# Joining two directions' VectorE steps and moving adaLN tiles among the heads of a gated-recurrence layer

## The chip, the cores and the metric

One Trainium2 chip, 8 cores. Each core computes a share of the output tokens (64 of 512 rows of the latent stream) and reads the weights itself. The metric is the device time in microseconds of the slowest core. Median of the runs shown of the kernel before: 1112.56 us (1112.24 to 1112.89).

## The reference, cut to what matters

One layer over 512 latent and 256 context tokens of width 2048, float32:

```python
sh1, sc1, g1, sh2, sc2, g2 = split(silu(c) @ w_ada + b_ada, 6)
h = modulate(rms_norm(x, norm1_gain), sh1, sc1)            # and the same for ctx with c_ctx
cols = split(h @ w_in, ...)                                # u, v | q, i, f_fwd, f_bwd, g
a = gmlp_group(u, v, w_s, b_s, v_gain)                     # 8 heads of 128
f = lb + (1 - lb) * sigmoid(z); k = 1 - f                  # 8 heads, two directions
# per head and direction, chunked: state = decay * state + k^T v;  o = q * state
y = rms_norm(o_fwd + flip(o_bwd)) * silu(g)                # heads 0-3 raster order, 4-7 column order
x = x + g1 * (concat(a, y) @ w_out)
x = x + g2 * (relu(modulate(rms_norm(x), sh2, sc2) @ w_ff1) ** 2 @ w_ff2)
out = rms_norm(x, final_gain)
```

The adaLN product `silu(c) @ w_ada` is needed in two parts: shift and scale 1 ahead of everything, the other four (g1, sh2, sc2, g2) only from the first residual on.

## The kernel before, in words

**Transfers.** SyncE issues all weight transfers on one queue, in the order of its program (lines 454 to 544). A transfer moves 512 KB, 128 x 1024 floats. What it loads comes in units (ring of 6 "raw" slots, `RAW1`) and in adaLN tiles (3 slots, `ADA_SLOTS`).

**Units.** `stream_order` (lines 88 to 104) writes out the order by hand: units 0 to 11 hold two heads' gates in pairs, units 12 to 119 are mixed of "own" units (q, v, g, u columns of the core's own tokens, line 1320, eight to a group), "ada" units (a part of adaLN that TensorE multiplies, line 1358) and 20 gate units, at 25, 31, 38, 43, 48, 53, 58, 63, 68, 73, 78, 82, 86, 90, 94, 99, 103, 107, 110 and 113. Units 120 to 135 hold the values and are walked through in passes. Behind them come 288 ring units (32 of the output projection, 128 and 128 of the MLP) in a second ring of 42 slots (`RING2`): 12 slots that are free early (hi, raw, keys, and ada once all tiles are multiplied), 24 "h" slots that come free in four groups of six as the second values pass advances (`mixed_tokens`, `wait_slot`), and the rest behind it.

**A gate unit** is loaded, split by ScalarE into a rounded part (`hi`, line 584) and by GpSimd into the rest (`lo`, line 552, two halves), and multiplied by TensorE at eight k steps (lines 1442 to 1444). TensorE waits for the first half of `lo` (`wait_unit`, line 1234).

**A head** on VectorE: `prep_raster` (heads 0 to 3, line 935) or `prep_column` (heads 4 to 7, line 975), then levels i: `meet` (line 1020) copies the keys and queries of a level, `grow` (line 1046) multiplies them by decays, `merge` (line 1077, its copies at 1092 and 1095) takes level i-1's scores out of TensorE's bank. TensorE's `scores(h, i)` (line 1330) waits for `level_ready` and for the merge before. `STEP_AT[h]` says at which unit and k step each score and the last product ("far") stand: head 2 at (43, 7), (48, 1), (48, 3), (48, 5), (48, 7), (53, 1), (53, 3) and (53, 5), head 3 at (58, 4), (58, 6), (63, 0), (63, 2), (63, 4), (63, 6), (68, 0) and (68, 2), for instance.

**adaLN tiles.** 104 tiles of 128 x 1024 are multiplied with a row and summed by VectorE (line 894). `ADA_PLAN` gives the place of each in VectorE's program by a table: so many ahead of a head ("before"), behind its preparation ("prep"), behind each level's merge, and at its end. Per head these are 15, 8, 7, 9, 11, 9, 11, 22, and 12 stand behind the heads. `ADA_UNIT[m]` is the unit during which tile m is due. SyncE issues tile m behind the load of unit `ADA_UNIT[m] + 2`, and `load_ada` (line 499) first waits until tile m-3 is multiplied:

```python
def load_ada(m):
    if m >= ADA_SLOTS:
        sp.wait_ge(ada_summed, m - ADA_SLOTS + 1)
    sp.dma_start(ada_w[:, m % ADA_SLOTS], w_adat[m])...
```

72 tiles are loaded by unit 119, 32 among the loads of the values passes, by `PASSES` (line 208): ahead of each of the 16 values units so many tiles and so many ring units.

Of the kernel before, what the change touches and what calls it, by code (L numbers as in the profile page):

```python
# [72 lines left out]
ADA_BEHIND = 2  # L73
# [70 lines left out]

ADA_PLAN = []
for _h in range(HEADS):
    _at = STEP_AT[_h]
    _before, _prep, _level, _end = (
        (8, 0, (0, 1, 1, 1, 1, 1, 1), 1), (0, 1, (1, 1, 1, 1, 0, 1, 1), 1), (0, 1, (0, 1, 1, 1, 1, 1, 1), 0), (1, 1, (1, 1, 1, 1, 1, 1, 1), 0),
        (0, 4, (1, 1, 1, 1, 1, 1, 1), 0), (0, 3, (0, 1, 1, 1, 1, 1, 1), 0), (0, 4, (1, 1, 1, 1, 1, 1, 1), 0), (2, 2, (2, 2, 2, 2, 2, 2, 2), 4))[_h]  # L150
    _first = PAIR_UNITS + 1 if _h == 0 else STEP_AT[_h - 1][STEPS][0]
    ADA_PLAN.append((("before", _h), _before, _first))
    ADA_PLAN.append((("prep", _h), _prep, _at[0][0] - 2))
# [8 lines left out]
assert len(ADA_UNIT) == 2 * ADA_COLUMNS, len(ADA_UNIT)  # L162

# [44 lines left out]
PASSES = ((0, 0), (0, 0), (2, 2), (4, 0), (4, 3), (4, 0), (4, 0), (5, 0), (4, 2), (4, 0), (20, 0), (0, 5), (0, 6), (0, 0), (0, 6), (0, 0))  # L208
# [8 lines left out]
def build(nc, xt, chunk_t, w_stream, w_gates, w_ada1, w_adat, c_row_in, consts, meet_mask, ws_t, bs_row, out):  # L217
    with ExitStack() as stack:
# [206 lines left out]
        def column(h):  # L425
            return h >= RASTER_HEADS
# [9 lines left out]

        offsets = [0]
# [16 lines left out]
        def _(sp):  # L454
# [56 lines left out]
            for u in range(PAIR_UNITS, U_VALUES):  # L511
# [5 lines left out]
                while ada_next < len(ADA_UNIT) and ADA_UNIT[ada_next] + ADA_BEHIND <= u:  # L517
# [284 lines left out]
        def _(dve):  # L802
# [131 lines left out]

            def prep_raster(h):
# [20 lines left out]
                for d, src in enumerate((d_fwd, d_bwd)):  # L956
                    step(dve.tensor_reduce(own[:, d], src[:, 0:near].rearrange("p (r c) -> p c r", c=GRID_W), AX.X, ALU.add))
# [17 lines left out]
            def prep_column(h):  # L975
# [4 lines left out]
                pair = [gates[:, 2 * d:2 * d + 2].rearrange("p a (r c) -> p a r c", c=GRID_W) for d in range(2)]  # L980
                k_pair = [keys[:, 2 * d:2 * d + 2].rearrange("p a (r c) -> p a r c", c=GRID_W) for d in range(2)]

                masked(gates[:, 0], gates[:, 1], M_BEFORE, ROWS)
                step(dve.memset(k_pair[0][:, :, ROWS - 1], 1.0))
                step(dve.memset(k_pair[1][:, :, 0], 1.0))
# [6 lines left out]
                ends = kq  # L992
# [741 lines left out]
```

## Time and profile before

| | us |
|---|---|
| median of 2 runs | 1112.56 |
| the profiled execution | 1111.37 |
| its span (slowest core) | 1109.6 |
| TensorE busy | 906.6 (82%) |
| VectorE busy | 436.6 (39%) |
| ScalarE busy | 205.3 (19%) |
| GpSimd busy | 98.2 (9%) |
| transferred | 321.86 MB, mean 290 GB/s |

The profile is of one execution, on the slowest core. In its rows PE is TensorE's matmul, PEld its weight load, DVE VectorE, ACT ScalarE, POOL GpSimd, SP (SPq) SyncE's queue; L492 is a line of the kernel. PEclk is the granted TensorE clock as a share of full speed. Idle time stands in square brackets behind a row, with what ended it.

### The profile page before, as it was taken

The page shows a single profiled execution, that of the slowest core. Times are in us where ns is not written, and L with a number is a line of the kernel's source. Part 1 is how long each engine was busy: PE and PEld are TensorE (multiplying, and loading weights), DVE is VectorE, ACT ScalarE, POOL GpSimd, SP SyncE. Part 2 cuts the span into 40 slices and gives each one's busy share as a digit, 9 for nine tenths or more (in the row PEclk, how much of TensorE's full clock was granted, in tenths as well). Part 3 has the DMA queues.
Part 4 walks back from the last instruction along what each step waited for, and adds up shares of the span by engine and source line. Part 5 has one row for each costly group of instructions (what it writes and reads, how often), then busy time and mean ns, then how long its engine had stood idle before and what let it go on. Part 6 is the DMA issues. An engine that isn't in the chain of part 4 may idle for free.

```text
span 1109.6 us, 13214 instructions; the slowest of 8 cores (1094.9 to 1109.6 us)
## 1 busy us (share of the span) xinstructions
PE 906.6 (82%) x5264; PEld 535.5 (48%) x5264; DVE 436.6 (39%) x1104; ACT 205.3 (19%) x341; POOL 98.2 (9%) x68
## 2 busy tenths in 40 slices
PE   0389998999898798999999779898777776767675
PEld 0156664557676577776899665433112211211122
DVE  4645544787686677678565401200000000000001
ACT  4423322232121121221433100111000000000000
POOL 0113321111021122221000000000000000000000
PEclk9889998999999899999999889899999999899998
DMA  9999997996876868577579899999999999999994
GB/s 276 326 283 327 324 327 249 310 292 227 293 275 213 259 232 275 207 258 259 178 258 288 264 324 306 329 329 328 334 326 325 334 318 337 330 328 332 324 333 167
DMA packets 89102, 321.86 MB, mean 290 GB/s; under 512 B 11728, under 2 KB 11856, under 8 KB 88272
## 3 DMA queue, kind: packets, MB, share of 16 engines
q1 hardware_dynamic: 89040, 321.01, 88.0%
q8 instruction: 42, 0.69, 0.3%
q14 instruction: 20, 0.16, 0.1%
HBM read 320.45 MB, written 0.52 MB: 289 GB/s over the span
## 4 chain that ended last, share of the span: by engine, by line
DMA 44%; PE 28%; DVE 4%; issue 1%; SPq 1%; ACT 0%; POOL 0%; DVEq 0%
DMA ring<-in_w_stream 29%; DMA ada_w<-in_w_adat 10%; PE bank L1320 9%; PE bank L1442 3%; DMA raw<-in_w_stream 3%; PE bank L1443 3%; PE bank L1444 3%; DVE ada_w L894 2%; PE bank L1346 2%; DMA raw<-in_w_gates 1%; PE bank L1477 1%; PE bank L1395 1%; PE bank L1547 1%; PE bank L1493 1%; SPq L492 1%
## 5 line engine op out<-in xcount | busy, mean ns | idle before, releaser
L1320 PE MATMUL bank<-ring,hid 128*64 128x512 f32 x512 | 138.4, 632 | 57.1 <-DMA ring<-in_w_stream 56.8
L894 DVE SCALAR_TENSOR_TENSOR ada_w<-ada_w,c_row 128x1024 f32<-128x1024 f32 x104 | 132.3, 1281 | 78.0 <-DMA ada_w<-in_w_adat 77.7
L1320 PE MATMUL bank<-ring,xs 128*64 128x512 f32 x512 | 130.0, 624 | 29.6 <-DMA ring<-in_w_stream 26.5
L552 POOL TENSOR_TENSOR lo<-raw,hi 128x512 fp32r<-128x512 f32 x64 | 98.0, 1552 | 410.0 <-ACT hi L584 410.0
L1442 PE MATMUL bank<-hl,hi 128*128 128x512 f32 x320 | 117.1, 366 | 2.7 <-POOL lo L552 2.1
L1443 PE MATMUL bank<-hl,hi 128*128 128x512 f32 x320 | 110.3, 345 | 0.0
L1444 PE MATMUL bank<-hl,lo 128*128 128x512 f32 x320 | 110.0, 344 | 0.0
L1320 PEld LDWEIGHTS bank<-ring,hid 128*64 128x64 f32 x512 | 27.4, 138 | 161.6 <-DMA ring<-in_w_stream 154.9
L1320 PEld LDWEIGHTS bank<-ring,xs 128*64 128x64 f32 x512 | 31.2, 139 | 115.6 <-DMA ring<-in_w_stream 83.8
L1193 DVE SCALAR_TENSOR_TENSOR x<-bank,mod,x 128x64 f32<-128x64 f32 x16 | 3.4, 277 | 196.0 <-PE bank L1547 196.0
L1203 DVE TENSOR_TENSOR hid<-squares 128x256 f32<-128x256 f32 x16 | 6.8, 425 | 178.2 <-ACT squares L711 178.2
L1442 PEld LDWEIGHTS bank<-hl,hi 128*128 128x128 f32 x320 | 62.1, 194 | 18.9 <-POOL lo L552 5.3
L1257 PE MATMUL bank<-ada_w,cs_wide 128*32 128x256 f32 x512 | 35.8, 411 | 43.1 <-DMA ada_w<-in_w_ada 43.0
L584 ACT ACTIVATE hi<-raw 128x1024 fp32r<-128x1024 f32 x32 | 33.9, 1059 | 193.5 <-DMA raw<-in_w_gates 165.4
L704 ACT ACTIVATE turn_in<-bank 128x512 f32<-128x512 f32 x24 | 14.3, 597 | 286.8 <-PE bank L1320 286.8
L1443 PEld LDWEIGHTS bank<-hl,hi 128*128 128x128 f32 x320 | 62.2, 194 | 8.1 <-issue 0.8
L1444 PEld LDWEIGHTS bank<-hl,lo 128*128 128x128 f32 x320 | 61.8, 193 | 7.6
L1493 PE MATMUL bank<-s_hi,hl 128*128 128x256 f32 x192 | 59.2, 308 | 0.0
L1292 PE MATMUL bank<-hl,hi 128*128 128x512 f32 (+1 forms) x128 | 49.8, 389 | 10.2 <-DVE hl L872 10.2
L1494 PE MATMUL bank<-s_lo,hl 128*128 128x256 f32 x192 | 55.9, 291 | 0.0
L1495 PE MATMUL bank<-s_hi,hl 128*128 128x256 f32 x192 | 55.8, 291 | 0.0
L1293 PE MATMUL bank<-hl,hi 128*128 128x512 f32 (+1 forms) x128 | 47.0, 367 | 0.0
(196 smaller groups left out, 1207.5 us busy)
## 6 DMA issues: line engine op xcount, KB each, us to landing
ring<-in_w_stream SPq DMA_DIRECT2D x288, 512.0 KB, 19.1
ada_w<-in_w_adat SPq DMA_DIRECT2D x104, 512.0 KB, 6.6
raw<-in_w_stream SPq DMA_DIRECT2D x98, 512.0 KB, 7.3
ada_w<-in_w_ada SPq DMA_DIRECT2D x64, 512.0 KB, 11.8
raw<-in_w_gates SPq DMA_DIRECT2D x32, 512.0 KB, 9.5
x_all<-in_xt SPq DMA_DIRECT2D x4, 1536.0 KB, 17.7
early<-in_w_stream SPq DMA_DIRECT2D x6, 512.0 KB, 12.7
chunk<-in_chunk_t SPq DMA_DIRECT2D x1, 1024.0 KB, 26.7
```

Source lines behind the costliest of these rows:

```text
L552: pool.tensor_tensor(lo_of(u)[:, half], raw_of(u)[:, half], hi_of(u)[:, half].bitcast(F32), ALU.subtract).then_inc(lo_done, 1)
L894: dve.scalar_tensor_tensor(w, w, 1.0, c_row[:, half], ALU.mult, ALU.mult, accum_out=sums[:, n:n + 1]).then_inc(ada_summed, 1)
L1257: mm = pe.matmul(B_ADA1[32 * a:32 * a + 32, 0:wide], cs_wide[:, k], ada1_w[n % ADA1_SLOTS][:, at:at + wide], start=(k < 2), stop=(k >= KT ...
L1292: pe.matmul(dst, wh, h_hi[:, kt, t], start=start, stop=False, skip_group_check=True)
L1293: pe.matmul(dst, wh, h_lo[:, kt, t], start=False, stop=False, skip_group_check=True)
L1320: mm = pe.matmul(dst[half * OWN:(half + 1) * OWN, :], src[:, 2 * i + half, 0:OWN], raw_of(u)[:, half * HALF:(half + 1) * HALF], start=firs ...
L1442: pe.matmul(dst, wh, h_hi[:, kt, t], start=(kt == 0), stop=False)
L1443: pe.matmul(dst, wh, h_lo[:, kt, t], start=False, stop=False)
L1444: mm = pe.matmul(dst, wl, h_hi[:, kt, t], start=False, stop=(kt == KT - 1))
L1493: pe.matmul(dst, hh, s_hi[:, g, b], start=(b == 0), stop=False)
L1494: pe.matmul(dst, hh, s_lo[:, g, b], start=False, stop=False)
L1495: mm = pe.matmul(dst, hlow, s_hi[:, g, b], start=False, stop=(b == 5))
```

## The change

Three things change together.

1. **One access pattern for both directions.** Where VectorE made the forward and the backward direction's copy or product by an instruction each, one instruction with a strided pattern (`view`) now does both: in `prep_raster` the two reductions, the two scalings and the two query products; in `prep_column` the seven pairs of row products (128 x 128 each) become seven products of 128 x 256; in `meet` four copies of a raster level become one, and four of a column level two; in `grow` four products of a raster level become two. `k_meet` and `q_meet` become one tile `met`.
2. **More tiles among the heads.** The table `PLAN` gives 20, 9, 12, 13, 13, 13, 13 and 11 tiles to the heads and none behind them. There is a new place, "mid", between the two scans of `prep_column`. 97 tiles are loaded by unit 119, 7 in the values passes; `PASSES` is rewritten.
3. **Another rule for when a tile is loaded.** `ADA_LOAD[m]` is the lesser of `ADA_UNIT[m] + 2` and `ADA_UNIT[m-3] + 4`.

```diff
+PLAN = (
+    (12, 0, 0, (0, 1, 1, 1, 1, 1, 1), 2), (0, 0, 1, (1, 1, 1, 1, 0, 1, 1), 2), (0, 0, 2, (1, 1, 2, 1, 2, 1, 1), 1), (1, 0, 2, (1, 2, 1, 2, 1, 2, 1), 0),
+    (0, 1, 4, (1, 1, 1, 1, 1, 1, 1), 1), ...
-        (8, 0, (0, 1, 1, 1, 1, 1, 1), 1), (0, 1, (1, 1, 1, 1, 0, 1, 1), 1), (0, 1, (0, 1, 1, 1, 1, 1, 1), 0), (1, 1, (1, 1, 1, 1, 1, 1, 1), 0),
-        ...
+ADA_LOAD = [min(ADA_UNIT[_m] + 2, ADA_UNIT[_m - ADA_SLOTS] + 4) if _m >= ADA_SLOTS else 0 for _m in range(2 * ADA_COLUMNS)]
-PASSES = ((0, 0), (0, 0), (2, 2), (4, 0), (4, 3), (4, 0), (4, 0), (5, 0), (4, 2), (4, 0), (20, 0), (0, 5), (0, 6), (0, 0), (0, 6), (0, 0))
+PASSES = ((0, 0), (1, 1), (1, 1), (2, 1), (2, 1), (2, 1), (2, 0), (2, 0), (20, 4), (0, 2), (0, 0), (0, 1), (0, 6), (0, 0), (0, 6), (0, 0))
 # SyncE, behind load_unit(u)
-                while ada_next < len(ADA_UNIT) and ADA_UNIT[ada_next] + ADA_BEHIND <= u:
+                while ada_next < len(ADA_UNIT) and ADA_LOAD[ada_next] <= u:
                     load_ada(ada_next)
 # prep_column
+                ada(("mid", h))
                 dve.wait_ge(gate_ready, 2 * h + 2)
 ...
-                    step(dve.tensor_tensor(k_pair[0][:, :, r], k_pair[0][:, :, r + 1], pair[0][:, :, r + 1], ALU.mult))
-                    step(dve.tensor_tensor(k_pair[1][:, :, s], k_pair[1][:, :, s - 1], pair[1][:, :, s - 1], ALU.mult))
+                    step(dve.tensor_tensor(rows_of(keys_flat, r, s), rows_of(keys_flat, r + 1, s - 1), rows_of(gates_flat, r + 1, s - 1), ALU.mult))
 # meet, a raster level
-                    step(dve.tensor_copy(qd[:, :, half], pairs_of(kq[:, src], L)[:, :, half]))
-                    step(dve.tensor_copy(k_dst[:, :, 0], pairs_of(kq[:, 0], L)[:, :, 0]))
-                    dve.tensor_copy(k_dst[:, :, 1], pairs_of(kq[:, 3], L)[:, :, 1]).then_inc(level_ready, 1)
+                    src = view(kq, 0, (2 * L, 2 * OWN // (2 * L)), (2 * OWN + L, 2), (1, L))
+                    dst = met[:, i % 2].rearrange("p x t -> p (x t)").rearrange("p (b two l) -> p b two l", two=2, l=L)
+                    dve.tensor_copy(dst, src).then_inc(level_ready, 1)
 # grow, a raster level
+                        for first, half, across in ((0, 0, view(tot, at + 1, (128, 2), (2, blocks), (0, L))),
+                                                    (2, 1, view(tot, 128 + at, (-128, 2), (2, blocks), (0, L)))):
+                            part = view(kq, first * OWN + half * L, (OWN, 2), (2 * L, blocks), (1, L))
+                            step(dve.tensor_tensor(part, part, across, ALU.mult))
```

How this moves SyncE's loads, by the order in which its program issues them. `ada_w` is an adaLN tile, `early` and `raw` are slots of units, `in_w_stream` holds own and ada units, `in_w_gates` gate units. First the stretch from unit 12 to gate 25, before the change:

```order
L502 DMA ada_w<-in_w_adat 128x1024 x3
L492 DMA early_81<-in_w_stream 128x1024
L492 DMA early_82<-in_w_stream 128x1024
L492 DMA early_83<-in_w_stream 128x1024
L492 DMA early_84<-in_w_stream 128x1024
L502 DMA ada_w<-in_w_adat 128x1024 x5
L492 DMA early_85<-in_w_stream 128x1024
L492 DMA early_86<-in_w_stream 128x1024
L492 DMA raw_60<-in_w_stream 128x1024 x7
L492 DMA raw_60<-in_w_gates 128x1024
```

The same stretch after it:

```order
L513 DMA ada_w<-in_w_adat 128x1024 x3
L503 DMA early_81<-in_w_stream 128x1024
L503 DMA early_82<-in_w_stream 128x1024
L503 DMA early_83<-in_w_stream 128x1024
L503 DMA early_84<-in_w_stream 128x1024
L513 DMA ada_w<-in_w_adat 128x1024 x9
L503 DMA early_85<-in_w_stream 128x1024
L503 DMA early_86<-in_w_stream 128x1024
L513 DMA ada_w<-in_w_adat 128x1024 x3
L503 DMA raw_60<-in_w_stream 128x1024 x7
L503 DMA raw_60<-in_w_gates 128x1024
```

Nine tiles instead of five stand ahead of units 16 and 17 (`early_85`, `early_86`), and three more ahead of unit 18, the first of the seven `raw` units. The second place is the stretch of gates 43, 48 and 53, before the change:

```order
L502 DMA ada_w<-in_w_adat 128x1024 x3
L492 DMA raw_60<-in_w_stream 128x1024 x2
L492 DMA raw_60<-in_w_gates 128x1024
L502 DMA ada_w<-in_w_adat 128x1024
L492 DMA raw_60<-in_w_stream 128x1024 x4
L492 DMA raw_60<-in_w_gates 128x1024
L492 DMA raw_60<-in_w_stream 128x1024 x2
L502 DMA ada_w<-in_w_adat 128x1024 x4
L492 DMA raw_60<-in_w_stream 128x1024 x2
L492 DMA raw_60<-in_w_gates 128x1024
```

And after it:

```order
L513 DMA ada_w<-in_w_adat 128x1024 x3
L503 DMA raw_60<-in_w_stream 128x1024 x2
L513 DMA ada_w<-in_w_adat 128x1024 x3
L503 DMA raw_60<-in_w_gates 128x1024
L503 DMA raw_60<-in_w_stream 128x1024 x2
L513 DMA ada_w<-in_w_adat 128x1024 x2
L503 DMA raw_60<-in_w_stream 128x1024 x2
L513 DMA ada_w<-in_w_adat 128x1024
L503 DMA raw_60<-in_w_gates 128x1024
L503 DMA raw_60<-in_w_stream 128x1024 x2
L513 DMA ada_w<-in_w_adat 128x1024 x3
L503 DMA raw_60<-in_w_stream 128x1024 x2
L513 DMA ada_w<-in_w_adat 128x1024 x3
L503 DMA raw_60<-in_w_gates 128x1024
```

Directly ahead of each of the three gates there is now a group of tiles: tiles 29 to 31 ahead of gate 43, tile 34 ahead of gate 48, tiles 38 to 40 ahead of gate 53. Before, the last tiles ahead of gate 53 were 24 to 27, two units further ahead.

## Rows read from the trace of the kernel before

**Rows 1.** The page's chain of waits: its shares by line.
```profile
DMA ring<-in_w_stream 29%; DMA ada_w<-in_w_adat 10%; PE bank L1320 9%; PE bank L1442 3%; DMA raw<-in_w_stream 3%; PE bank L1443 3%; PE bank L1444 3%; DVE ada_w L894 2%; PE bank L1346 2%; DMA raw<-in_w_gates 1%; PE bank L1477 1%; PE bank L1395 1%; PE bank L1547 1%; PE bank L1493 1%; SPq L492 1%
```

**Rows 2.** Busy by stretch: us; PE, PEld, DVE, ACT, POOL; PEclk, DMA share, GB/s.
```profile
200.00:527.00 327.00, 303.98 (x1765) 225.48 (x1763) 243.39 (x724) 69.40 (x97) 62.63 (x40) 0.97 0.77 257
605.00:676.00 71.00, 55.29 (x445) 49.11 (x445) 14.57 (x23) 9.06 (x21) 0.00 (x0) 0.88 0.92 288
676.00:1098.00 422.00, 326.81 (x1400) 97.66 (x1399) 22.16 (x67) 24.36 (x50) 0.00 (x0) 0.98 0.99 326
```

**Rows 3.** SyncE's waits: who is waited for, us in total, times, longest.
```profile
SPq L502 <- DVE ada_w L894: 196.8, 66, 16.0
```

**Rows 4.** TensorE's waits from 190 to 530 us, first and last of ten.
```profile
PE bank L1346 <- DVE score L1092: 10.2, 3, 6.1
...
PE bank L1452 <- POOL lo L552: 0.2, 1, 0.2
```

**Rows 5.** Timeline of SyncE's queue, 171 to 197 us: start, us, what.
```profile
171.48 6.95 SPq L502 DMA_DIRECT2D ada_w<-in_w_adat  x5
...
180.30 11.84 SPq L492 DMA_DIRECT2D raw<-in_w_stream  x7
```

**Rows 6.** VectorE's timeline, the first and the last of those five tiles.
```profile
175.70 1.23 DVE L894 SCALAR_TENSOR_TENSOR ada_w<-ada_w,c_row 128x1024 f32<-128x1024 f32 x1 [1.95 <-DMA ada_w<-in_w_adat]
...
184.35 1.23 DVE L894 SCALAR_TENSOR_TENSOR ada_w<-ada_w,c_row 128x1024 f32<-128x1024 f32 x1 [0.84 <-DMA ada_w<-in_w_adat]
```

**Rows 7.** SyncE's queue ahead of gate 53 (four tiles).
```profile
276.36 8.63 SPq L502 DMA_DIRECT2D ada_w<-in_w_adat  x4
```

**Rows 8.** The chain between 285 and 300 us: start, us, what.
```profile
285.51 0.43 SPq L492
...
285.98 8.63 DMA raw<-in_w_gates
...
294.64 1.07 ACT hi L584
...
295.77 1.27 POOL lo L552
```

**Rows 9.** TensorE's timeline from gate 48's end into gate 53.
```profile
290.51 0.33 PE L1348 MATMUL bank<-q_meet,k_meet 128*64 128x64 f32 x2
...
292.01 3.65 PE L1320 MATMUL bank<-raw,chunk 128*64 128x512 f32 x16
297.09 0.50 PE L1442 MATMUL bank<-hl,hi 128*128 128x512 f32 x1 [1.43 <-POOL lo L552]
...
298.33 0.33 PE L1348 MATMUL bank<-q_meet,k_meet 128*64 128x64 f32 x2
...
300.89 0.33 PE L1348 MATMUL bank<-q_meet,k_meet 128*64 128x64 f32 x2
```

**Rows 10.** TensorE's timeline: a score of gate 78; three ada units.
```profile
382.09 1.94 PE L1346 MATMUL bank<-q_meet,keys 128*128 128x64 f32 x8 [6.05 <-DVE score L1092]
...
411.08 1.50 PE L1358 MATMUL bank<-raw,cs_row 128*32 128x256 f32 x24
```

**Rows 11.** VectorE's timeline in a raster level of head 3.
```profile
319.71 0.27 DVE L1028 COPY q_meet<-kq 128x32 f32<-128x32 f32 x2
...
320.25 0.23 DVE L1061 TENSOR_TENSOR tot<-tot 128x64 f32<-128x64 f32 x1
...
323.12 0.21 DVE L1095 COPY_PREDICATED score<-mask,bank 64x64 f32<-64x64 uint8 x1
323.26 1.21 DVE L894 SCALAR_TENSOR_TENSOR ada_w<-ada_w,c_row 128x1024 f32<-128x1024 f32 x1
```

**Rows 12.** Busy by stretch, behind the wait at gate 78 (columns as rows 2).
```profile
382.00:386.00 4.00, 3.91 (x15) 3.65 (x16) 2.24 (x8) 0.00 (x0) 0.00 (x0) 0.53 1.12 321
```

**Rows 13.** ScalarE's timeline: steps of the second values pass (first, a late one, last).
```profile
606.77 0.38 ACT L678 ACTIVATE p_sb<-bank 128x256 f32<-128x256 f32 x1 [2.54 <-PE bank L1495]
...
650.97 0.38 ACT L678 ACTIVATE p_sb<-bank 128x256 f32<-128x256 f32 x1 [10.69 <-PE bank L1495]
...
675.36 0.38 ACT L678 ACTIVATE p_sb<-bank 128x256 f32<-128x256 f32 x1 [2.54 <-PE bank L1495]
```

More of the change, by code:

```diff
@@ L435, in scores_of, with view @@
             return tile[:, h // 4, first:last, c:c + OWN]
+        def view(tile, at, *dims):
+            whole = tile[:]
+            return bass.AP(whole.tensor, whole.offset + at, [list(whole.ap[0])] + [list(d) for d in dims])
+        K_F, Q_B, K_B, Q_F = range(4)
         offsets = [0]
@@ L955, in prep_raster @@
                 own = totals(0)
-                for d, src in enumerate((d_fwd, d_bwd)):
-                    step(dve.tensor_reduce(own[:, d], src[:, 0:near].rearrange("p (r c) -> p c r", c=GRID_W), AX.X, ALU.add))
+                step(dve.tensor_reduce(own, view(keys_flat, 0, (SEQ, 2), (1, GRID_W), (GRID_W, NEAR_ROWS)), AX.X, ALU.add))
                 settled()
@@ L979, in prep_column, with rows_of @@
                 dve.wait_ge(scores_done, STEPS * h)
-                pair = [gates[:, 2 * d:2 * d + 2].rearrange("p a (r c) -> p a r c", c=GRID_W) for d in range(2)]
-                k_pair = [keys[:, 2 * d:2 * d + 2].rearrange("p a (r c) -> p a r c", c=GRID_W) for d in range(2)]
+                def rows_of(tile, fwd, bwd, *kinds):
+                    at = fwd * GRID_W + sum(kinds) * SEQ
+                    dims = () if kinds else ((SEQ, 2),)
+                    return view(tile, at, (2 * SEQ + (bwd - fwd) * GRID_W, 2), *dims, (1, GRID_W))
                 masked(gates[:, 0], gates[:, 1], M_BEFORE, ROWS)
-                step(dve.memset(k_pair[0][:, :, ROWS - 1], 1.0))
-                step(dve.memset(k_pair[1][:, :, 0], 1.0))
+                step(dve.memset(rows_of(keys_flat, ROWS - 1, 0), 1.0))
                 step(dve.memset(decay_c[:, 1, CTX - 1:CTX], 1.0))
@@ L1060, in grow @@
                 if i < LEVELS:
+                    t = totals(i - 1).rearrange("p d (b two) -> p d b two", two=2)
                     step(dve.tensor_tensor(totals(i), t[:, :, :, 0], t[:, :, :, 1], ALU.mult))
-                    for d, half, slot in ((0, 0, 0), (1, 1, 3)):
-                        if column(h):
-                            k = keys[:, (1, 3)[d]].rearrange("p (r b two l) -> p r b two l", r=ROWS, two=2, l=L)[:, :, :, half]
-                            step(dve.tensor_tensor(k, k, across(d, 1 - half, True), ALU.mult))
-                        else:
-                            k = pairs_of(kq[:, slot], L)[:, :, half]
-                            step(dve.tensor_tensor(k, k, across(d, 1 - half), ALU.mult))
@@ L1069, in grow @@
-                for d, half, slot in ((0, 1, 2), (1, 0, 1)):
-                    qh = pairs_of(kq[:, slot], L)[:, :, half]
-                    made = dve.tensor_tensor(qh, qh, across(d, 1 - half), ALU.mult)
-                    if i == LEVELS and d == 1:
+                    if column(h):
+                        for d, half, slot in ((0, 0, 1), (1, 1, 3)):
+                            k = view(keys_flat, slot * SEQ + half * L, (GRID_W, ROWS), (2 * L, blocks), (1, L))
+                            across = view(tot, 128 * d + at + 1 - half, (0, ROWS), (2, blocks), (0, L))
+                            step(dve.tensor_tensor(k, k, across, ALU.mult))
+                    else:
+                        for first, half, across in ((0, 0, view(tot, at + 1, (128, 2), (2, blocks), (0, L))),
+                                                    (2, 1, view(tot, 128 + at, (-128, 2), (2, blocks), (0, L)))):
+                            part = view(kq, first * OWN + half * L, (OWN, 2), (2 * L, blocks), (1, L))
+                            step(dve.tensor_tensor(part, part, across, ALU.mult))
@@ L1341, in scores @@
                     pe.wait_ge(own_out, 2)
-                q = q_t[:, h] if i == 0 else q_meet[:, i % 2]
+                q = q_t[:, h] if i == 0 else met[:, i % 2, 1]
                 if column(h):
@@ L1347, in scores @@
                 else:
-                    mm = pe.matmul(B_SCORE[0:OWN, 0:OWN], k_meet[:, i % 2 if i else 0], q, start=True, stop=True)
+                    mm = pe.matmul(B_SCORE[0:OWN, 0:OWN], met[:, i % 2, 0], q, start=True, stop=True)
                 mm.then_inc(scores_done, 1)
```

66 lines of the change are left out of this document (23 added, 43 removed).

## The prediction, written before the result

> **What bounds the kernel now.** I read the chain of waits first, then busy time by stretch, then what SyncE waits for, and last the timelines around single gates. The chain [rows 1] holds more transfers than matmuls, but they are not spread evenly. From 200 to 527 us TensorE is busy 304 of 327 us at a granted clock of 0.97, and the DMA engines 0.77: the heads are TensorE's [rows 2]. From 605 to 676 us, in the second values pass, TensorE is busy 55.3 of 71 us and the clock falls to 0.88. From 676 to 1098 us the DMA engines are at 0.99 and bring 326 GB/s: 137.6 MB, or 262 ring units of 0.524 MB, one each 1.61 us. So 26 of the 288 ring units had landed by 676 us, and the end of the kernel is "when the values passes end, plus 1.61 us for each ring unit still missing, plus a tail of 11 us".
>
> There is one transfer queue, and SyncE fills it in program order. It waited 196.8 us in all, up to 16 us at a time, for VectorE to multiply a tile and free its slot [rows 3]. While it waits there, every unit and gate behind that tile waits too. TensorE's waits for the heads' chains between 190 and 530 us are ten groups, from 10.2 us down to 0.2 us, about 24 us together [rows 4].
>
> **Gain 1: the values passes lose their tiles.** 32 tiles stand among the loads of the passes now, 7 after the change, and those in the first pass. In the second pass one step takes 0.38 + 2.54 = 2.92 us where nothing is late; the row at 650.97 shows a step that waited 10.69 us. There are 17 of these rows from 606.77 to 675.36, so 16 steps took 68.6 us where 46.7 would do: 21.9 us too much [rows 13]. I take all of it as gone. In the 47 us pass the ring can fill its 12 early slots and the 18 "h" slots that come free by three quarters of it: 30 units instead of 26, 4 x 1.61 = 6.4 us. Together -28 us. Bounds: 0, if the pass is slow for another reason than its tiles, and -30.
>
> **Gain 2: stalls in the heads.** The three or four tiles ahead of the first levels of heads 4 to 6 are now loaded many units earlier, so the 6.05 us wait at gate 78 [rows 10] should halve. Of the 24 us [rows 4] I let 13 go, with 2 us of low clock behind them: -15. Bounds 0 and -24.
>
> **The joins** take 244 instructions off VectorE by the count of the order. In a raster head, four copies of a level go from 319.71 to 320.25, 0.54 us [rows 11]; one copy of 128 columns takes, I estimate, 0.2, so a level with its two products less is 0.35 us shorter. 28 raster levels make 10 us; I take as much again for the column heads, where seven of fourteen row products go: 20 us of VectorE's time. Against it stand 25 more tiles before the values phase, each 1.21 us [rows 11]: 30 us. VectorE is busy 243 of 327 us there [rows 2], and 84 us of idle time covers the 10 that remain, so I count 0; without that cover it is +10, and at best the shorter chains give -5.
> The four copies follow each other at 0.135 us apiece [rows 11]. The Trainium skill ("VectorE: DVE Perf Modes", section on the TRN2 errata) gives a VectorE instruction a measured fixed term of about 150 cycles at 0.96 GHz; by that 244 instructions would be an estimated 38 us, the joins would pay for all 25 tiles, and rival 4 below would fall away.
>
> **Loss A: units 16 to 24.** Before, five tiles stand ahead of the last two early units and none between these and unit 18; now nine, and three more behind (the first piece of the order). Tile after tile must be landed and multiplied before the next but two can be issued. The five tiles show the pace: issued from 171.48 on, multiplied at 175.70 to 184.35, 8.65 us for four, 2.16 us per tile with the transfer, and 1.2 if only VectorE counted [rows 5, 6]. Unit 18 went out at 180.30 [rows 5]. Seven more tiles ahead of it are 8 to 15 us; four ahead of the early units are 5 to 9 us. TensorE has nothing else to do there. I take +10, between 5 and 15.
>
> **Loss B: a gate's load now stands behind a tile that the gate before it must free.** This is the largest term. SyncE issues tile m only when VectorE has multiplied tile m-3, and VectorE takes the tile of a level after it has merged that level's score, which TensorE makes at a given k step of a gate. Before, gate 53's load stood behind tile 27, which waits for tile 24 (head 2, level 1). SyncE stood 8.63 us at those tiles [rows 7] and the load went out at 285.98; TensorE started the gate at 297.09, after 1.43 us of waiting [rows 8, 9]. After, tile 40 stands ahead of gate 53 (second piece of the order), and it waits for tile 37, the second tile of head 2, level 4, whose score comes one k step before the end of gate 48.
> The loop in numbers: score 0.33 us, merge 0.22, two tiles 2 x 1.21, the issue of tile 40 about 0.43 as for a unit: the gate's load goes out 3.4 us after the score starts [rows 8, 9, 11]. TensorE has left one k step (half of 300.89 - 298.33, 1.28 us) and four own units (3.65): 4.9 us [rows 9]. From issue to first matmul L passes. So TensorE stands still for L - 1.5 us.
> L has two ends. A lone tile took 175.70 - 171.48 = 4.2 us [rows 5, 6]; with ScalarE's 1.07 and GpSimd's 1.27 for a gate's first half and the gaps [rows 8] that is 6.7. With units and tiles in flight ahead of it, gate 53 took 297.09 - 285.98 = 11.1 [rows 8, 9]. A blocked queue drains, and only a unit or two and the tile are ahead of the gate: I take 7.7, near the lone load.
> The Trainium skill ("DMA: Bandwidth & Descriptors", section on the anatomy of one DMA, for another issuing path) gives 2.0 us plus the bytes at 436 GB/s, an estimated 3.2 us for such a load where the row has 4.2. By that each of nine stalls would be 1 us shorter and the time some 9 us lower, near 1129, which is no longer slower by 2%.
> The other gates by the same sum, with an ada unit at 1.50 / 3 = 0.5 us [rows 10]:
> - Gate 48 waits for the tile of head 2, level 0 (last k step of gate 43): out 2.2 us after the score, 3.3 us of work left: L - 1.1.
> - Gates 63 and 68 wait for the second tile of head 3, levels 1 and 5, with two k steps and four ada units left, 4.6 us: L - 1.2 each.
> - Gates 43, 99, 73 and units 118 and 119 stand behind a tile freed earlier, with more work left: I estimate L - 4 each, gates 58 and 86 L - 6.7, gates 90, 103 and 107 2 us together.
> With L = 7.7: 6.2 + 6.6 + 2 x 6.5 + 4 x 3.7 + 2 x 1.0 + 2 = 45. With 6.7 it is 35, with 11.1 it is 79.
>
> **Clock.** Behind the 6.05 us wait of gate 78 the granted clock was 0.53 for 4 us [rows 10, 12]: the lower of the two levels, 1.9 us lost. Seven stalls of such length in Loss B: +13, between 4 and 20.
>
> **Sum.** 1109.6 (span) - 28 - 15 + 0 + 10 + 45 + 13 = 1134.6; with the 1.8 us that lie around the span 1136.4 for an execution like the profiled one (1111.37). The median of the runs shown is 1.2 above that: 1138.
>
> **Rivals.**
> 1. The stalls stay at the floor: L at 6.7 or a little under, Loss A at 5, low clock behind four stalls only (8). 1109.6 - 28 - 15 + 5 + 35 + 8 = 1115, 1118 as a median: no change. For it: after a stall the queue is empty. Against it: the tile's own 512 KB go ahead of the gate. The case shades into the forecast.
> 2. The plan works: gates come in time although tiles stand ahead of them. 1109.6 - 28 - 15 + 10 = 1077, 1080: faster. It decides if Loss B and the clock stay under some 10 us together. For it: 8.63 us of waiting in front of gate 53 cost TensorE only 1.43 us. Against it: there the last tile ahead was freed by a level three scores earlier than now.
> 3. Slower still: each stalled gate finds a full queue, L = 11.1. 1109.6 - 28 - 15 + 10 + 79 + 15 = 1171, 1174: slower. Against it: SyncE can't have filled the queue while it stood.
> 4. The joins don't pay for the tiles and VectorE becomes the bound, while the gates come in time: 1109.6 - 28 + 10 + 10 = 1102, 1105: no change. Against it: 84 us of idle time.
>
> **How the numbers follow.** A measurement of this kernel tells about 2% from no change: faster is under 1090, slower over 1135. Forecast 0.55, own range 1120 to 1158 (of it 0.38 over 1135); rival 1 0.20 (0.02 over 1135); rival 2 0.14 (0.02 over 1090); rival 3 0.08; rival 4 0.03. Slower 0.38 + 0.02 + 0.08 = 0.48, faster 0.12, same the other 0.40. The range 1095 to 1165 leaves out most of rival 2 and of rival 3, 0.2 together.
>
> **What would show it.** Right: SyncE's waits for tiles between 165 and 527 us grow, those behind 605 us vanish; TensorE idles 5 us and more ahead of gates 48, 53, 63 and 68, released by GpSimd's split; unit 18 is issued near 190; the second values pass takes 47 us and begins some 55 us later; the DMA stretch is shorter by 4 units. Wrong: if gate 53's load is issued before head 2, level 4 is merged, or gate 53 starts within 2 us of its units, Loss B falls and with it the sign; if the second pass still takes 60 us, Gain 1 was not the tiles'.

## The result: 4.9% slower, and where the time went

The changed kernel took 1168.66 us in the median of 11 runs, the kernel before 1112.82 in 10 runs beside it: a ratio of 1.0493, 95% interval 1.0467 to 1.0519. The forecast was 1138 with a range of 1095 to 1165. The direction was right, but the loss of 25 us came out as 56, beyond the range. Medians here take in executions in which one die ran at a lower clock and took longer; the ratios leave these out.

The spans of the cores come first. After the change core 7 ends last, and the cores lie 28 us apart:

```profile
core 0: 1149.7 us, clock 0.945
...
core 4: 1140.1 us, clock 0.944
...
core 7: 1168.2 us, clock 0.925
```

Next, busy time by stretch, cut at two places that both kernels have: from TensorE's first own unit (unit 12) to its last (unit 119), and from there to the end. Columns are as in [rows 2]. First the kernel before, core 0:

```profile
178.20:528.10 349.90, 321.34 (x1822) 231.78 (x1822) 251.41 (x742) 77.22 (x111) 62.63 (x40) 0.96 0.78 259
528.10:1109.00 580.90, 460.94 (x2512) 219.29 (x2512) 85.87 (x219) 68.36 (x142) 0.00 (x0) 0.96 0.93 305
```

The changed kernel, core 7, the slowest:

```profile
174.50:614.60 440.10, 346.83 (x1822) 248.91 (x1822) 254.76 (x574) 77.12 (x111) 60.24 (x40) 0.86 0.72 236
614.60:1168.00 553.40, 456.92 (x2512) 217.99 (x2512) 52.58 (x145) 68.37 (x142) 0.00 (x0) 0.97 0.90 296
```

The changed kernel, core 0, the one that was shown before:

```profile
175.20:594.60 419.40, 332.37 (x1822) 236.64 (x1822) 253.78 (x575) 77.20 (x111) 58.23 (x40) 0.90 0.74 248
```

The heads begin 3.7 us earlier on core 7, take 440.1 us instead of 349.9 (+90.2), and the rest takes 27.5 us less. The same 1822 matmuls keep TensorE busy for 346.8 instead of 321.3 us at a granted clock of 0.86 instead of 0.96: 25.5 of the 90 us I put down to the low clock. The other 64.7 are idle time (349.9 - 321.3 = 28.6 before, 440.1 - 346.8 = 93.3 after). On core 0 it is 58.4 us more idle and 11.0 us more at the lower clock. The same stretch, cut on every core at its own units, went from 348.0 to 424.2 us in the mean of the eight: 60.4 us more idle and 15.8 us more busy. VectorE is busy about as long as before (251 and 255 us), with 23 more tiles in the stretch (67 before, 90 after) and 168 of its rows fewer.

SyncE's waits answer to [rows 3]. On core 7 it now stands at tiles 351.8 us (on core 0 335.5) instead of 196.8:

```profile
SPq L513 <- DVE ada_w L905: 351.8, 93, 17.8
```

TensorE's waits between 170 and 600 us on core 0 answer to [rows 4]. VectorE's scores were first there with 10.2 us; now they come near the end, and waits for a gate lead: GpSimd's `lo` is the last step of a gate's load, and the row of ScalarE's `gates` is gate 48's, below. The four rows that name `lo` or `gates`, and one more of 5.6 us for `lo`, make 54 us for gates.

```profile
PE bank L1439 <- POOL lo L563: 26.0, 9, 8.5
PE bank L1317 <- DMA early<-in_w_stream: 14.5, 1, 14.5
PE bank L1317 <- DMA raw<-in_w_stream: 10.1, 4, 4.8
PE bank L1449 <- POOL lo L563: 7.6, 1, 7.6
PE bank L1345 <- POOL lo L563: 7.5, 1, 7.5
PE bank L1439 <- ACT gates L663: 7.5, 1, 7.5
...
PE bank L1343 <- DVE score L1092: 3.8, 2, 2.4
```

The second row is the start of the heads. SyncE's queue there (core 0) answers to [rows 5]: nine tiles hold the early units until 185.51, three more hold unit 18 until 193.23, where it went out at 180.30 before.

```profile
168.49 16.98 SPq L513 DMA_DIRECT2D ada_w<-in_w_adat  x9
185.51 0.91 SPq L503 DMA_DIRECT2D early<-in_w_stream  x2
188.05 5.14 SPq L513 DMA_DIRECT2D ada_w<-in_w_adat  x3
193.23 3.56 SPq L503 DMA_DIRECT2D raw<-in_w_stream  x6
```

The chain in front of gate 53 on core 0 answers to [rows 8]. Read it downwards: VectorE's merge of head 2, level 4, its tiles, the issue of tile 40, the gate's transfer, ScalarE, GpSimd, TensorE:

```profile
322.07 0.13 DVE score L1092
322.20 0.23 DVE ada_w L905
...
323.26 1.23 DVE ada_w L905 x3
...
324.51 0.33 SPq L513
...
324.88 7.21 DMA raw<-in_w_gates
...
332.12 1.06 ACT hi L595
...
333.25 1.27 POOL lo L563
...
334.56 0.80 PE bank L1439
```

It is the loop that the prediction described, with one link more on VectorE (it is named below, where the steps of the prediction are gone through). TensorE had ended the units in front of the gate at 326.0, so it stood for 8.5 us. Behind that wait the clock fell, and stayed low for longer than in [rows 12], behind which it was 1.00 again from 386 us on: here it is 0.50 for 4 us and 0.77 for 4 more.

```profile
326.00:334.50 8.50, 0.05 (x2) 0.00 (x0) 0.00 (x0) 2.35 (x3) 1.25 (x2) 0.71 0.91 300
334.00:338.00 4.00, 3.44 (x10) 2.71 (x11) 0.70 (x2) 0.77 (x2) 1.74 (x2) 0.50 0.01 5
338.00:342.00 4.00, 4.00 (x19) 3.29 (x19) 1.61 (x4) 0.00 (x0) 0.00 (x0) 0.77 0.55 177
```

And the second values pass, which answers to [rows 13]: the first and the last of its 17 rows on core 7. 742.26 - 694.82 = 47.4 us for 16 steps, where 68.6 stood.

```profile
694.82 0.38 ACT L689 ACTIVATE p_sb<-bank 128x256 f32<-128x256 f32 x1 [2.54 <-PE bank L1492]
...
742.26 0.38 ACT L689 ACTIVATE p_sb<-bank 128x256 f32<-128x256 f32 x1 [2.54 <-PE bank L1492]
```

### The profile page after: what moved, and what is told of

Read it like the earlier page. It is cut to its first block, busy times and chain, and to the rows that moved or that the text cites. A ratio compares the mean times of both kernels' runs of the same rounds, so it can differ in the third digit from the quotient of the medians.

```text
span 1168.2 us, 12970 instructions; the slowest of 8 cores (1140.1 to 1168.2 us)
## 1 busy us (share of the span) xinstructions
PE 927.3 (79%) x5264; PEld 551.1 (47%) x5264; DVE 404.7 (35%) x860; ACT 205.2 (18%) x341; POOL 96.2 (8%) x68
## 4 chain that ended last, share of the span: by engine, by line
DMA 36%; PE 32%; DVE 5%; issue 2%; ACT 1%; POOL 1%; SPq 1%; DVEq 0%; ACTq 0%
DMA ring<-in_w_stream 27%; PE bank L1317 8%; DMA raw<-in_w_gates 6%; PE bank L1439 3%; PE bank L1440 3%; PE bank L1441 3%; DMA ada_w<-in_w_adat 3%; PE bank L1490 2%; PE bank L1474 2%; PE bank L1343 2%; PE bank L1491 2%; PE bank L1492 2%; DVE ada_w L905 2%; PE bank L1506 2%; POOL lo L563 1%
## 5 line engine op out<-in xcount | busy, mean ns | idle before, releaser
L1439 PE MATMUL bank<-hl,hi 128*128 128x512 f32 x320 | 123.5, 386 | 38.0 <-POOL lo L563 29.9
L1317 PE MATMUL bank<-ring,xs 128*64 128x512 f32 x512 | 128.5, 621 | 29.2 <-DMA ring<-in_w_stream 25.8
L905 DVE SCALAR_TENSOR_TENSOR ada_w<-ada_w,c_row 128x1024 f32<-128x1024 f32 x104 | 132.9, 1293 | 37.1 <-DMA ada_w<-in_w_adat 37.1
L1440 PE MATMUL bank<-hl,hi 128*128 128x512 f32 x320 | 117.1, 366 | 0.0
L1441 PE MATMUL bank<-hl,lo 128*128 128x512 f32 x320 | 116.2, 363 | 0.0
L1317 PEld LDWEIGHTS bank<-ring,hid 128*64 128x64 f32 x512 | 27.5, 138 | 153.9 <-DMA ring<-in_w_stream 147.0
L1439 PEld LDWEIGHTS bank<-hl,hi 128*128 128x128 f32 x320 | 67.3, 210 | 56.9 <-POOL lo L563 46.3
L1441 PEld LDWEIGHTS bank<-hl,lo 128*128 128x128 f32 x320 | 66.9, 209 | 8.6
L1440 PEld LDWEIGHTS bank<-hl,hi 128*128 128x128 f32 x320 | 67.1, 210 | 8.2
L1490 PE MATMUL bank<-s_hi,hl 128*128 128x256 f32 x192 | 57.6, 300 | 0.0
L1289 PE MATMUL bank<-hl,hi 128*128 128x512 f32 (+1 forms) x128 | 49.6, 388 | 9.5 <-DVE hl L883 9.5
L1492 PE MATMUL bank<-s_hi,hl 128*128 128x256 f32 x192 | 54.3, 283 | 0.0
L1092 DVE COPY_PREDICATED score<-mask,bank 64x64 f32<-64x64 uint8 (+1 forms) x48 | 15.9, 331 | 102.8 <-PE bank L1345 63.7
```

Of the source, the lines that this page charges most:

```text
L905: dve.scalar_tensor_tensor(w, w, 1.0, c_row[:, half], ALU.mult, ALU.mult, accum_out=sums[:, n:n + 1]).then_inc(ada_summed, 1)
L1289: pe.matmul(dst, wh, h_hi[:, kt, t], start=start, stop=False, skip_group_check=True)
L1317: mm = pe.matmul(dst[half * OWN:(half + 1) * OWN, :], src[:, 2 * i + half, 0:OWN], raw_of(u)[:, half * HALF:(half + 1) * HALF], start=firs ...
L1439: pe.matmul(dst, wh, h_hi[:, kt, t], start=(kt == 0), stop=False)
L1440: pe.matmul(dst, wh, h_lo[:, kt, t], start=False, stop=False)
L1441: mm = pe.matmul(dst, wl, h_hi[:, kt, t], start=False, stop=(kt == KT - 1))
```

## The experiments

Theory Q: a gate's load stands in SyncE's queue behind a tile whose slot comes free too late. Its main rival, theory V: 25 more tiles are more than VectorE can do among the heads. The kernels ran on different chips (the kernel before took 1099 to 1113 us on them), so each is given as a ratio to the kernel before on its own chip, with its 95% interval.

### The change taken apart: rule, table, joins

The first four ran on one chip. `e1_gate_first` moves only tiles that stood one or two units ahead of a gate:

```diff
+for _m in range(ADA_SLOTS, 2 * ADA_COLUMNS):
+    _next = [_g for _g in GATE_OF if ADA_LOAD[_m] < _g <= ADA_LOAD[_m] + 2]
+    if _next:
+        ADA_LOAD[_m] = min(_next)
```

> The changed kernel, but a tile that would be issued one or two units ahead of a gate is issued just behind that gate's load. Theory Q (the queue: gates wait behind tiles whose slots come free too late; on core 0 the waits ahead of gates 31, 38, 43, 48, 53, 63, 68 and 99 grew by 50 us in all): these waits shrink to some 10 us, the loss at units 16 to 24 stays at 12, and the time is 1105 to 1125 us. Theory V (25 more tiles are more than VectorE and the queue can take among the heads, wherever they stand): over 1150 us. If the waits shrink but the time stays over 1140, the low clock was not the stalls' doing.

`e2_old_rule` keeps the new table and takes back the rule:

```diff
-ADA_LOAD = [min(ADA_UNIT[_m] + 2, ADA_UNIT[_m - ADA_SLOTS] + 4) ...]
+ADA_LOAD = [ADA_UNIT[_m] + 2 if _m >= ADA_SLOTS else 0 for _m in range(2 * ADA_COLUMNS)]
```

> The changed kernel with its new table of tiles, but each tile issued two units behind the unit in which it is due, as before the change (10 tiles instead of 7 fall to the values passes). Theory Q: the last tile ahead of gates 53, 63 and 68 is then one that comes free two to four scores earlier or before the gate unit, so the waits ahead of gates shrink to some 10 us, unit 16 still comes late by some 8; 1100 to 1125 us. Theory V: over 1150 us, as the count of tiles is all but the same.

`e3_joins_only` takes back rule, table and passes, `e4_rule_only` table and passes:

```diff
 # e3_joins_only: both lines; e4_rule_only: without the second
-PLAN = ((12, 0, 0, (0, 1, 1, 1, 1, 1, 1), 2), ...)   PASSES = ((0, 0), (1, 1), ...)
+PLAN = ((8, 0, 0, (0, 1, 1, 1, 1, 1, 1), 1), ...)   PASSES = ((0, 0), (0, 0), (2, 2), ...)
+ADA_LOAD = [ADA_UNIT[_m] + 2 if _m >= ADA_SLOTS else 0 for _m in range(2 * ADA_COLUMNS)]
```

> Only the joined instructions of VectorE: table, rule and passes as before the change. Theory Q and theory V: 1106 to 1113 us, 0 to 6 us faster than before, from shorter chains to the scores at gates 78 and 94. If the joins cost something (strided patterns slower than two plain ones), slower than 1116.

> The joined instructions and the new rule of when a tile is issued, with the old table (72 to 75 tiles among the heads) and the old passes. Theory Q: gates 53, 63, 68 and 99 again stand behind a tile that a late score of the gate before frees, one tile instead of two; waits of 5 to 8 us ahead of each, 3 tiles ahead of unit 18; 1135 to 1155 us. Theory V: the count is the old one, so no change, 1106 to 1116 us.

| kernel | rule | table | us | ratio, interval |
|---|---|---|---|---|
| joins only | old | old | 1097.26 | 0.9968, 0.9946 to 0.9991 |
| rule only | new | old | 1138.75 | 1.0335, 1.0316 to 1.0354 |
| old rule | old | new | 1119.50 | 1.0176, 1.0153 to 1.0199 |
| gate first | new, moved | new | 1134.73 | 1.0313, 1.0291 to 1.0335 |
| the change | new | new | (own chips) | 1.0493, 1.0467 to 1.0519 |

The new rule costs 3.7% with the old count of tiles and 3.1% with the new one. TensorE's waits with the rule alone (core 0) are above all waits for gates: these two rows and two more of 5.6 and 5.3 us make 32.6 us, where the joins alone have 5.7.

```profile
PE bank L1439 <- POOL lo L563: 14.8, 5, 6.5
PE bank L1345 <- POOL lo L563: 6.9, 1, 6.9
```

That settles the first question: with 72 to 75 tiles among the heads, about as many as before, the loss is there, as large as theory Q had said. But the new table costs too, some 2% under the old rule, although it takes the tiles out of the passes; there theory Q had promised a ratio of 1.011 at most. Where it costs is in the waits of that run (core 0):

```profile
PE bank L1317 <- DMA early<-in_w_stream: 11.4, 1, 11.4
PE bank L1439 <- POOL lo L563: 11.1, 5, 3.1
PE bank L1343 <- DVE score L1089: 6.6, 2, 4.0
```

The start (12 tiles ahead of the first head instead of 8) takes 11.4 us where the joins alone have 5.3, and the gates, with three more rows of 2.2 to 3.1, take 19 us where they have 5.7. All waits for VectorE together are 10.3 us, and 11.2 with the joins alone: they did not grow. And "gate first" fell short as well, 1.031 where 0.99 to 1.01 was expected. Its waits on core 0 tell what was left:

```profile
PE bank L1322 <- DMA early<-in_w_stream: 11.4, 1, 11.4
PE bank L1444 <- POOL lo L568: 10.8, 5, 4.0
PE bank L1322 <- DMA raw<-in_w_stream: 9.6, 4, 4.8
PE bank L1360 <- DMA raw<-in_w_stream: 8.7, 7, 2.7
PE bank L1348 <- DVE score L1097: 7.6, 3, 5.2
```

The gates' waits went from 54 to 21 us (10.8 and three rows of 2.6 to 4.1 below), not to 10; the units behind the gates now wait at the moved tiles, and VectorE's scores are late by 7.6 us instead of 3.8. The joins gain 0.3%, inside what was expected.

### Every gate free of tiles

```diff
+_done = []   # the unit in which a tile is multiplied; a preparation's of heads 0 to 3: that of its first score
+ADA_LOAD = [0 if _m < 3 else 15 if _m < 8 else min([_g for _g in _gates if _g > _done[_m - 3]] + [118 ...])]
-PLAN = ((12, 0, 0, ...   +PLAN = ((8, 0, 0, ...
```

> The changed kernel with every tile issued right behind a gate's load, and only behind the first gate after the unit in which the tile three before it is multiplied, so that no gate ever stands behind a tile that is not free yet; 8 tiles instead of 12 ahead of the first head (4 go behind the heads), 93 loaded by unit 119, 11 in the values passes. Theory Q: no wait over 3 us ahead of a gate that was not there before, unit 16 at its old place, and the 21 tiles taken from the passes give back what they promised: 20 to 28 us under the joins alone, that is 1070 to 1085 us where the kernel before has 1101. Theory V: VectorE with 21 more tiles is late for the scores, waits for VectorE's scores take the place of those for loads, over 1110.

1121.28 us beside 1109.64, a ratio of 1.0103, 1.0067 to 1.0139: better than any with the new table, and still not the gain that theory Q had promised. Theory V's number (over 1110 us where the kernel before has 1101) came in. The loss at the start was gone, and from unit 119 on the kernel was 18 us shorter than with the joins alone (core 0 of both: 554.1 against 572.3 us). The heads were 26 us longer: 370.7 against 344.9 us, of it 20 us idle. TensorE waited 13 us for gates instead of 6, 18 for VectorE instead of 11, and 7.8 for unit 119. The chain of this kernel between 300 and 375 us (core 7) shows why VectorE is late: it stands at tiles that land 10 to 13 us after their issue, since units and gates are ahead of them.

```profile
295.00 10.21 DMA ada_w<-in_w_adat
...
316.95 13.34 DMA ada_w<-in_w_adat
...
358.01 11.38 DMA ada_w<-in_w_adat
```

Transfers of tiles make 46.6% of that stretch's chain. In heads 2 and 3 the new table has two tiles at some levels, and levels follow each other every 2.6 us [rows 9]. Three slots hold one and a half such levels, 4 us, and a tile's transfer alone takes 4.2 [rows 5, 6]. So either the tile holds the queue in front of a gate, or the gate holds the tile and VectorE's chain waits. V had said that VectorE would be late, but for its own time; Q had not said it. As I now read it, the count matters through the slots. That is not shown: no run changed the number of slots, as there is no room for a fourth, and none shortened VectorE's work in this kernel.

### Is it VectorE's time?

```diff
-dve.scalar_tensor_tensor(w, w, 1.0, c_row[:, half], ...)
+dve.scalar_tensor_tensor(w[:, 0:128], w[:, 0:128], 1.0, c_row[:, half, 0:128], ...)
```

> The changed kernel, but each adaLN tile's multiplication on VectorE takes 128 of its 1024 columns (it leaves the other 896 out of the sum); all transfers, their order and all waits are as they were. A tile costs VectorE some 0.3 instead of 1.2 us. Theory V (VectorE's own time for 25 more tiles makes the loss): the loss goes, a ratio to the kernel before under 1.01. Theory Q (a slot comes free late because of the score ahead of it and the transfer behind it): each stalled gate gains the 0.9 to 1.8 us of its one or two tiles, units 16 to 24 some 8 us, together 15 to 25: a ratio of 1.025 to 1.037.

1150.45 us, a ratio of 1.0302, 1.0255 to 1.0349. This kernel leaves 896 of each tile's 1024 columns out of the sums. The group of the tiles' products, busy 132.9 us in the changed kernel, was at 34.2:

```profile
L905 DVE SCALAR_TENSOR_TENSOR ada_w<-ada_w,c_row 128x128 f32<-128x128 f32 x104 | 34.2, 342 | 57.7 <-DMA ada_w<-in_w_adat 57.6
```

98 us less of VectorE's work took the ratio from 1.0493 to 1.0302, inside what the earlier slots alone should give, and not under 1.01. So two fifths of the loss hang on when VectorE is done with a tile, as theory Q has it, and the rest does not. Theory V fell as the cause of the loss of the changed kernel.

### What made the gate's load so long

Gate 53 took 9.7 us from its issue to TensorE, I had taken 7.7. Two units are issued within 1 us behind the gate; do they slow it?

```diff
                 load_unit(u)
+                if u in GATE_OF and 43 <= u < 110:
+                    sp.wait_ge(*landed(u))
```

> The changed kernel, but behind the load of each gate from 43 to 107 SyncE waits until that gate has landed before it issues the next transfers. It tells why issue to first matmul took 9.7 us at gate 53 where I forecast 7.7. Theory S (the two units issued within 1 us behind the gate share its 16 engines, so the gate lands late): a stalled gate's transfer falls from 7.2 to some 5.5 us, each of seven to nine stalls is 1.5 to 2 us shorter, 10 to 18 us in all: a ratio of 1.030 to 1.040. Theory F (what is issued later takes nothing from the gate; only what is ahead does): no shorter transfers, a ratio of 1.045 to 1.055.

1162.36 us, a ratio of 1.0615, 1.0557 to 1.0673: theory S fell. The ratio lies over the range of theory F too, but the transfers are as F has them. The transfers of gates 48 and 53 on core 0 with nothing issued behind them until they had landed, in that kernel's chain:

```profile
295.66 4.50 DMA raw<-in_w_gates
...
320.88 6.98 DMA raw<-in_w_gates
```

They are 4.50 and 6.98 us against 4.82 and 7.21 in the changed kernel. What is issued later took little from these two gates; holding it back cost 1.2% more. The two gates differ in what goes out ahead, which is my reading of the rest and was not varied: at gate 53 tiles 39 and 40 went out inside 1.5 us ahead of it, and its transfer took 7.21 us; at gate 48, with one tile 0.4 us ahead, the changed kernel's chain (core 0) has 4.82. There another link makes up for it:

```profile
299.77 4.82 DMA raw<-in_w_gates
...
304.60 0.02 ACT hi L595
...
305.68 1.28 ACT L659
...
306.97 0.61 ACT gates L659
...
307.60 0.82 ACT gates L663
...
308.56 0.77 PE bank L1439
```

ScalarE, in the order of its program, first splits the late gate and only then empties the bank of the gate ahead, with a table load of 1.28 us between. TensorE waits for that bank, and L is 308.56 - 299.77 = 8.8 although the transfer was short.

### The start, alone

```diff
-PLAN = ((12, 0, 0, (0, 1, 1, 1, 1, 1, 1), 2), ...   +PLAN = ((8, 0, 0, (0, 1, 1, 1, 1, 1, 1), 2), ...
```

> The changed kernel with 8 tiles instead of 12 ahead of the first head (4 go behind the heads); table, rule and passes otherwise as changed. If Loss A (units 16 to 24 late by 12 us on core 0 of the changed kernel) is on the path: four tiles fewer ahead of unit 16, three instead of three still ahead of unit 18, 6 to 8 us less, less a few us for four tiles more in the passes: a ratio of 1.038 to 1.046. If later waits would have covered the start anyway: no change, 1.047 to 1.053.

1157.72 us, a ratio of 1.0481, 1.0430 to 1.0533. Unit 24 began 28 us behind unit 12 on core 0 instead of 39, but the time did not come down by what the interval can show, and it overlaps with both expectations. Four more tiles in the passes take something back. Unit 24 began 12.6 us later in the changed kernel (core 0) than before; how much of that later waits would have covered is left open.

### A version that beats both

If one tile a level is what three slots can bring, heads 0 to 3 should keep their table, and heads 4 to 6, whose scores follow each other a little more slowly (3.0 us against 2.6 in the last run below), can take more. With the old table and rule for heads 0 to 3, the new table for heads 4 to 6 with each tile behind the first gate after the one that frees its slot, and two tiles a level in head 7:

```diff
+PLAN = ((8, 0, 0, ..., 1), (0, 0, 1, ..., 1), (0, 0, 1, ..., 0), (1, 0, 1, ..., 0),
+        (0, 1, 4, (1, 1, 1, 1, 1, 1, 1), 1), ... , (0, 1, 3, (2, 2, 2, 2, 2, 2, 2), 4))
+ADA_LOAD = [ADA_UNIT[_m] + 2 ...]        # and where tile m-3 is due at unit 68 or later:
+        ADA_LOAD[_m] = min([_g for _g in _gates if _g > ADA_UNIT[_m - ADA_SLOTS]] + [118])
```

> The joined instructions; for heads 0 to 3 the table and the rule from before the change (one tile a level, issued two units late), for heads 4 to 6 the new table with each tile issued behind the first gate after the one that frees its slot, for head 7 two tiles a level and 4 at its end. 82 tiles by unit 119, 22 in the values passes; in the second pass the two groups of six ring units stand one value unit later. Theory Q with three slots as the limit (two tiles a level need more than three slots can bring; one a level is free): the heads take no longer than with the joins alone, the passes gain 8 to 15 us: a ratio of 0.98 to 0.99 to the kernel before. If tiles cost the heads anywhere: over 1.00.

> The joins alone, table and rule as before the change; only the two groups of six ring units in the second values pass stand one value unit later, where their slots are free. My reading of Gain 1 blamed the tiles in the passes for all of the 21.9 us; in the run with the joins alone SyncE stands at a ring unit's slot (line 503) 5 to 10 us at a time in the second pass, with value units behind it. If that is part of it: 5 to 10 us under the joins alone, a ratio of 0.988 to 0.993. If the tiles are all of it: no change, 0.995 to 0.999.

`e6_half` took 1099.11 us beside 1113.35, a ratio of 0.9876, 0.9840 to 0.9913. `e8_passes`, with only the ring units of the second pass moved, 1109.80, 0.9964 (0.9940 to 0.9987), the same as the joins alone. Its second pass still took 65.9 us for 16 steps (core 0), where the joins alone have 66.8: the slots of the ring were not what made that pass long. The tiles, which stand in it in both of these kernels and not in the changed one, are what is left. The last step puts the last tiles behind unit 119 instead of ahead of it:

```diff
-... + [118])
+... + [119])
```

> The kernel that beat both (one tile a level in heads 0 to 3, new table behind the gates for heads 4 to 6), with the last tiles behind unit 119 instead of ahead of it, since TensorE waited 4.6 to 7.1 us for unit 119 there. Theory Q: that wait shrinks to some 2 us, 3 to 5 us less: a ratio of 0.982 to 0.986. If SyncE's wait for the slot of unit 119 (gate 113) sets it: no change, 0.986 to 0.990.

1084.51 us beside 1099.84, a ratio of 0.9843, 0.9806 to 0.9879. TensorE no longer waits for unit 119 (it had, 4.6 to 7.1 us); the interval overlaps with that of the step before. The heads of its core 0 take 340.7 us, where the joins alone have 344.9, with 10 tiles more loaded by unit 119. So these tiles, which stand in heads 4 to 6 and mostly outside their levels, cost the heads nothing. Heads 0 to 3 have one tile a level in both kernels; that two tiles a level are what costs there remains a reading, since the kernel with every gate free of tiles differs from this one in the rule for these heads too. In this kernel's stretch between 600 and 660 us, the second pass, TensorE is busy all the time (core 6):

```profile
600.00:660.00 60.00, 60.00 (x525) 51.93 (x523) 8.28 (x15) 12.69 (x30) 0.00 (x0) 1.00 0.92 305
```

## Why the prediction missed, step by step

- **Gain 1, right.** -28 forecast, -27.5 measured on core 7 from the end of unit 119 to the end of the span, -25.8 on core 0. The second pass gave 21.2 us of 21.9. That its length was the tiles' was only argued then; the run with the ring units moved bears it out. Two of its signs were off: the second pass began 88 us later on core 7 (66 on core 0), not 55, and SyncE's waits for tiles did not vanish but moved into the first pass (46.4 us on core 7), where TensorE was busy 78.1 of 80.2 us all the same.
- **Gain 2**, forecast -15, of it 13 us of waiting. On core 0 TensorE's waits for VectorE fell from 17.4 us in four rows to 3.8 in one, 13.6 us less. Whether the earlier tiles did it, or TensorE's own lateness at the gates gave VectorE the time, no run separates. Against it stand 5.5 us of waits for own and ada units inside the heads where 0.8 stood, a term that the sum had at nothing.
- **The joins.** Alone they are worth 0.3%. They took 20.8 us off VectorE's busy time (core 0, 436.6 to 415.8 us), the 20 of the prediction. The estimate of 38 us by the Trainium skill ("VectorE: DVE Perf Modes", section on the TRN2 errata) was further off; the measurement decides.
- **Loss A**, forecast +10, bounds 5 to 15. On core 0 unit 24 began 38.6 us behind unit 12 instead of 22.9, 15.7 more: just over the upper bound. TensorE's one wait for the early units went from 4.9 to 14.5 us, and 4.79 came for unit 18. What of it reached the end stayed open.
- **Loss B, right in mechanism and place, too small.** TensorE waited 8.4, 7.5, 8.5, 7.6, 7.5 and 5.6 us for gates 43, 48, 53, 63, 68 and 99 on core 0, where the sum had 3.7, 6.6, 6.2, 6.5, 6.5 and 3.7. All gates and unit 119 (4.3 us) together made 58.5 us where 4.7 stood before: +54 instead of +45. The step that failed is "L = 7.7, near the lone load". L was 334.56 - 324.88 = 9.7 at gate 53: a blocked queue does drain, but the tile's own slot is not the only one that comes free late. Two tiles of one level are freed 1.2 us apart, so two tiles go out just ahead of the gate, and its transfer took 7.2 us instead of the lone 4.2. At gate 48, where L was 8.8, it was ScalarE's order. The rough "L - 4" for gates 43 and 99 came out 4.7 and 1.9 us short. At gate 53 the loop had one more link than I had listed: its score came at 319.50 and the merge only at 322.0, since VectorE first had to end the squares of another stage (L922 and L924), until 321.3.
- The rival reading by the Trainium skill ("DMA: Bandwidth & Descriptors", section on the anatomy of one DMA), 2.0 us plus the bytes at 436 GB/s for one transfer, was further off: 3.2 us by the page, 4.8 and 7.2 measured in the two chains. The measurement decides; the page's figure is a fit for another issuing path.
- **Clock**, forecast +13 less 2. On core 0 it was 11.0, on the mean of the eight cores 15.8, on the slowest 25.5. I had priced a wait at 1.9 us of low clock from one row; behind gate 53 it was 2 + 0.9 = 2.9. The length of the wait alone does not tell it: behind the 8.4 us at gate 43 (core 0) the clock was 0.56 for 4 us and then 1.00.
- **The slowest core.** The sum was made on core 0, which was the slowest in the execution profiled before, 7.9 us over the mean of its eight. In the execution profiled after, core 0 came to 1149.7, 3.2 under the mean, so core 0 against core 0 shows too little of the loss. The mean of the cores rose from 1101.7 to 1153.0 us, 51 instead of the 25 of the sum. Of the 26 missing, 18 are idle time in the heads (60 instead of 42 for Gain 2, Loss A and Loss B together), 5 are clock, and some 3 the rest of the kernel. The slowest core stood 15.3 over the mean instead of 7.9, and that makes the other 7 of the 34 us by which the span missed. Which core ends last changes from one execution to the next: over eleven of them core 0 took 1145.4 to 1168.2, and the slowest core stood 9.5 us over the mean of its execution on average, where the kernel before on the other chips has 7.0 to 8.9. So the waits cost every core; that they drive the cores far apart is not shown. Core 7 had the same waits as core 0, within 3.5 us at each gate, 14.5 us more in low clock and 6.3 in idle time; why its clock stayed low for longer was not settled.
- **Rivals.** Rival 3 (a full queue, 1174) came nearest in time, but not by its own reason: it had L at 11.1 and 79 us for the gates, where 8.8 and 9.7 and 54 us were measured. The rest came from the start, the clock and the slowest core, so that its time fits is luck; it had 0.08. Rival 4 fell: gates did not come in time, and the short multiply left most of the loss in place.

## What to carry to other kernels

Where one engine issues all transfers in program order, ask of every load that can wait: who frees its slot, when, and what urgent load stands behind it. Put loads that wait behind the urgent ones, in the place where the queue would wait for the same event anyway. And count slots against latency before adding work to an idle engine: that it has 84 us to spare says nothing if the buffers can't bring the tiles in time. Three buffers bring one every 2.6 us only while a tile holds its buffer for less than 7.8 us, by arithmetic; that this was the limit here is a reading. Where the slowest of several cores counts, make the sum for their mean and add the distance of the slowest: the core that was slowest in one profile is not the slowest in the next.

## What the runs showed of the hardware that I had not expected

- In these runs a transfer issued behind another on the same queue hardly delayed it: gate 53's took 7.21 us with two units right behind it and 6.98 with none, gate 48's 4.82 and 4.50. With two tiles just ahead (gate 53) it was longer than with one (gate 48).
- After 8.5 us without a matmul the granted clock was 0.50 for 4 us and 0.77 for the next 4; after 6 us it was 0.53 for 4 us [rows 12]. Over the heads TensorE was busy 332 to 347 us on the eight cores for the same 1822 matmuls, where it had been 319 to 326.
